# A depthwise convolution over eight token phases instead of four

### Which function is being tuned?

```python
D_MODEL, SEQ, D_FF, CONV_A_WIDTH = 1024, 2048, 2816, 31

def conformer_conv_mixer(x, buf, w_pw1, b_pw1, w_dw, b_dw, ln_g, ln_b, w_pw2, b_pw2):
    h = x @ w_pw1 + b_pw1                                  # (B,T,2D)
    a, g = jnp.split(h, 2, axis=-1)
    v = a * jax.nn.sigmoid(g)                              # GLU -> (B,T,D)
    c, new_buf = causal_dwconv(v, buf, w_dw)               # 31 taps, one filter per channel
    c = jax.nn.silu(layer_norm(c + b_dw, ln_g, ln_b))
    return c @ w_pw2 + b_pw2, new_buf
```

### Which lines change?

The prompt's tokens are sorted by eight phases of 256 tokens (the inputs are sorted so on the host, as before by four). The relayed v then has 8 phases of 16 channels on the partitions, and one 128 by 32 tap matrix yields two output phases for 16 channels: 4 or 5 steps of 256 columns, twice per item, since an item now holds two phases of half of two chunks. The tap matrices are no longer built by VectorE: the host packs them (`wtaps`, float32), eight DMAs of GpSimd's queue cast them to bf16 in DRAM (`tb`) in the first SwiGLU block, and SP loads one [128, 1280] set per item into four slots. The convolution's output has phases and channels mixed on the partitions, so the eviction and the SiLU run in two halves of 256 columns with their own bias, the LayerNorm sums use a selection matrix, and the SiLU's result goes into two slots of the weight ring (`zs`), from where eight DMAs for each pair of phases and half bring it to channel order in `XN`. The pair sums for the LayerNorm move from GpSimd to VectorE. The last chunk's v is written to DRAM in two parts.

```diff
-PH = 4
+PH = 8
 PW = SEQ // PH
-JTAPS = [9, 9, 8, 8]
+PAIRS = 4
+JTAPS = [5, 5, 5, 4]
-DG_SLOTS = 3
+HEAD = 6 * PW
+DG_SLOTS = 4
 ...
+def conv_part(i):
+    q, k = CONV_ITEMS[i]
+    return (k // 2, k % 2) if q == 0 else (k % 4, k // 4)
 ...
     for mp in range(4):
         yield "pw2", mp
+    for half in range(2):
+        yield "zs", half
     yield from ffn(1)
 ...
                     yield from self.pair_done(f, j0 + jp + 1, NT - 1)
+                    if f == 0:
+                        yield "cast_taps", (gi - 1) * 4 + jp // 2
 ...
+    def z_relay(self, q, c):
+        if c == 6 and q > 0:
+            yield "z_relay", q, 0
+        elif c == 9:
+            if q == 0:
+                yield "z_relay", q, 0
+            yield "z_relay", q, 1
 ...
             yield "conv", i, b
-            if 3 <= i + 2 < NITEM:
-                yield "taps", i + 2
+            if DG_SLOTS <= i + 3 < NITEM:
+                yield "taps", i + 3
 ...
+            if i % 2 == 0 and i > 0:
+                yield "ln_pair", i - 1
 ...
                 yield from self.ln_scalar(lq, lc)
+                yield from self.z_relay(lq, lc)
 ...
             if ti == 3:
                 self.nbanks = 6
+                for half in range(2):
+                    yield "refill", ("zs", half), ("z_relay", PAIRS - 1, half)
 ... TensorE: conv
-                for j in range(n):
-                    for g in range(4):
-                        mm = e.matmul(psum[32 * g:32 * g + 32, b, :], DGW[:, sl * 4 + g, j, :],
-                                      V4[:, c * 4 + g, VPAD - j:VPAD - j + PW],
-                                      start=(j == 0), stop=(j == n - 1), tile_position=(0, 32 * g))
+                for h in range(2):
+                    for j in range(n):
+                        for g in range(4):
+                            mm = e.matmul(psum[32 * g:32 * g + 32, b, h * PW:(h + 1) * PW], DGW[:, sl * 8 + h * 4 + g, j, :],
+                                          V8[:, (2 * cp + h) * 8 + half * 4 + g, VPAD - j:VPAD - j + PW],
+                                          start=(j == 0), stop=(j == n - 1), tile_position=(0, 32 * g))
 ... TensorE: pw2
-                first = [freed.get(b)] + [ln_silued.at("samples") if q == PH else ln_silued.at(q * KC + KC - 1) for q in PW2_NEEDS[ti]]
+                for q in PW2_NEEDS[ti]:
+                    first += [ln_silued.at("samples")] if q == PAIRS else [z_in[q][0].at(7), z_in[q][1].at(7)]
 ... ScalarE: evict
-                e.activation(out=cslot(i), in_=psum[:, b, :], func=AF.Identity, bias=ccol(C_BDW + CONV_ITEMS[i][1]), scale=1.0)
+                for h in range(2):
+                    e.activation(out=half_cols(cslot(i))[:, h, :], in_=psum[:, b, h * PW:(h + 1) * PW], func=AF.Identity,
+                                 bias=ccol(C_BDW8 + (2 * cp + h) * 2 + half), scale=1.0)
 ... ScalarE: z_silu
-                    e.activation(out=XN[:, c, q * PW:(q + 1) * PW], in_=cslot(i), func=AF.Silu, bias=ccol(C_LNB + c),
-                                 scale=ccol(C_LNG + c))
+                    for x in new(z_in[q - 1][half].at(7) if q else pw1ed.at(KC - 1, NT - 1)):
+                        e.wait_ge(*x)
+                    for h in range(2):
+                        c = 2 * cp + h
+                        e.activation(out=zs_part(half)[:, c, :], in_=half_cols(cslot(i))[:, h, :], func=AF.Silu,
+                                     bias=ccol(C_LNB8 + c * 2 + half), scale=ccol(C_LNG8 + c * 2 + half))
 ... VectorE: taps (GpSimd's add of ln_square, the same sum, goes)
-                e.tensor_tensor(
-                    out=DGW32[:, sl * 4:sl * 4 + 4, 0:n, :],
-                    in0=MASK32..., in1=WQP..., op=ALU.bitwise_and).then_inc(*taps_built.up(i))
+            elif what == "ln_pair":
+                e.tensor_tensor(out=CBB[:, i % 4, :], in0=cslot(i - 1), in1=cslot(i), op=ALU.add)
 ... GpSimd
+            elif what == "cast_taps":
+                e.dma_start(out=tb[4 * k:4 * k + 4].rearrange("i p m -> (i p) m"),
+                            in_=wtaps[4 * k:4 * k + 4].rearrange("i p m -> (i p) m"))
 ... SP
+            elif what == "taps":
+                for x in new(taps_cast[i // 4].at(0), convolved.at(i - DG_SLOTS) if i >= DG_SLOTS else None):
+                    e.wait_ge(*x)
+                e.dma_start(out=DG[:, sl, :], in_=tb[i]).then_inc(*taps_in[sl].up(i))
+            elif what == "z_relay":
+                for x in new(ln_silued.at(last, 1)):
+                    e.wait_ge(*x)
+                for g in range(4):
+                    for ph in range(2):
+                        p0, t0 = 32 * g + 16 * ph, (2 * q + ph) * PW
+                        e.dma_start(out=XN[half * 64 + g * 16:half * 64 + g * 16 + 16, :, t0:t0 + PW],
+                                    in_=zs_part(half)[p0:p0 + 16]).then_inc(*z_in[q][half].up(2 * g + ph))
 ... SP: relay_in
-                for q in range(PH):
-                    e.dma_start(out=V4[32 * q:32 * q + 32, c * 4:c * 4 + 4, VPAD:VW], in_=vbc[q]).then_inc(*relay_in[c].up(q))
+                for q in range(PH):
+                    e.dma_start(out=V8[16 * q:16 * q + 16, c * 8:c * 8 + 8, VPAD:VW], in_=vbc[q]).then_inc(*relay_in[c].up(q))
```

More of the change, by code:

```diff
@@ L45 @@
 C_WCB = 352
-C_ID32 = 376
+C_SEL = 376
 C_EPS_RMS = 408
 C_EPS_LN = 409
-NCONST = 416
-PH = 4
-PW = SEQ // PH
-JTAPS = [9, 9, 8, 8]
-JOFF = [0, 9, 18, 26]
-NTAP = 34
-VPAD = 8
+C_BDW8 = 416
+C_LNG8 = 432
+C_LNB8 = 448
+NCONST = 464
+PH = 8
+PW = SEQ // PH
+PAIRS = 4
+QW = 2 * PW
+JTAPS = [5, 5, 5, 4]
+NTAP = 5
+TAPW = 8 * NTAP * 32
+VPAD = 4
 VW = VPAD + PW
-NG = D // 32
-DG_SLOTS = 3
+NG = D // 16
+HEAD = 6 * PW
+DG_SLOTS = 4
 NSLOT = 6
@@ L102 @@
 FINAL = 6
-CONV_ITEMS = [(q, c) for q in range(PH) for c in range(KC)]
+CONV_ITEMS = [(q, k) for q in range(PAIRS) for k in range(KC)]
 NITEM = len(CONV_ITEMS)
+def conv_part(i):
+    q, k = CONV_ITEMS[i]
+    return (k // 2, k % 2) if q == 0 else (k % 4, k // 4)
 class Signal:
@@ L651, in emit @@
     consts_in = landing("consts_in")
-    taps_in = landing("taps_in")
+    taps_cast = [landing("taps_cast%d" % k) for k in range(8)]
+    taps_in = [landing("taps_in%d" % s) for s in range(DG_SLOTS)]
     x_in = {(ti, j): landing("x_in%d_%d" % (ti, j)) for ti in range(NT) for j in range(X_PIECES[ti])}
@@ L658, in emit @@
     relay_out = [landing("relay_out%d" % c) for c in range(KC)]
+    relay_head = landing("relay_head")
+    z_in = [[landing("z_in%d_%d" % (q, half)) for half in range(2)] for q in range(PAIRS)]
     relay_in = [landing("relay_in%d" % c) for c in range(KC)]
@@ L793, in ln_banks, with half_cols, pair_quarters, zs_part @@
         return (6, 7) if q % 2 == 0 else (4, 5)
+    def half_cols(cols):
+        return cols.rearrange("p (h t) -> p h t", h=2)
+    def pair_quarters(i):
+        return cpair(i).rearrange("p a (h t) -> p (a h) t", h=2)
+    def zs_part(half):
+        return WR[:, SLOT["zs", half], :].rearrange("p (c t) -> p c t", c=KC)
+    def last_phases(ti):
+        t0 = TILES[ti][0]
+        return [q for q in range(PH) if t0 <= (q + 1) * PW - 4 < t0 + prompt_part(ti)]
+    def v_end(c, ti):
+        return v_made.at(c, ti, "samples" if ti == NT - 1 else last_phases(ti)[-1])
     def t_of(c):
@@ L889, in tensor @@
                 freed[bg] = sigmoided.at(c, ti)
[L890 removed]
+                freed[ba] = v_end(c, ti)
             elif what == "conv":
                 i, b = a
[L893 to L895 removed]
+                cp, half = conv_part(i)
+                sl, n = i % DG_SLOTS, JTAPS[CONV_ITEMS[i][0]]
+                early = new(freed.get(b), taps_in[sl].at(i), relay_in[2 * cp].at(PH - 1), relay_in[2 * cp + 1].at(PH - 1))
                 for x in early[:-1]:
                     e.wait_ge(*x)
[L898 to L905 removed]
+                for h in range(2):
[4 more added lines that the diff above has]
+                                          start=(j == 0), stop=(j == n - 1), tile_position=(0, 32 * g))
+                            if h == 0 and j == 0 and g == 0:
+                                for x in early[-1:]:
+                                    mm._wait_ge(*x)
                 mm.then_inc(*convolved.up(i))
[L907 removed]
+                freed[b] = evicted.at(i, 1)
             elif what == "ln_sum":
@@ L911, in tensor @@
                 s1b, s2b = ln_banks(q)
-                early = new(*((freed.get(s1b), freed.get(s2b)) if c == 0 else ()), ln_squared.at(i))
+                early = new(*((freed.get(s1b), freed.get(s2b)) if c == 0 else ()), sel_set.at(0), ln_squared.at(i),
+                            ln_paired.at(i) if c % 2 else None)
                 for x in early:
@@ L917, in tensor @@
                         continue
-                    for g in range(4):
-                        mm = e.matmul(psum[32 * g:32 * g + 32, bk, :], ONES[:, 0:32], mv[:, i % 4, :],
-                                      start=(c == c_first), stop=(c == KC - 1), tile_position=(0, 32 * g))
```

(109 more changed lines are left out.)

84 lines of the change are left out of this document (49 added, 35 removed).

### What did one profiled run look like?

How to read it: one execution, slowest core, us unless ns; L and a number is a source line. 1 busy time by engine, 2 the same in 40 slices (tenths; PEclk the granted TensorE clock), 3 DMA queues, 4 the chain that set the end, 5 groups by cost and what they waited for, 6 DMA issues and landing times.

```text
span 2355.5 us, 33650 instructions; the slowest of 8 cores (2352.4 to 2355.5 us)
## 1 busy us (share of the span) xinstructions
PE 2329.0 (99%) x14183; PEld 1294.3 (55%) x14183; DVE 940.6 (40%) x1611; ACT 579.8 (25%) x1029; POOL 450.6 (19%) x450
## 2 busy tenths in 40 slices
PE   7999999999999999999999999999999999999998
PEld 3555555555545555555555555555555555555554
DVE  3342332463687242332452323225655634224227
ACT  4301101342575101001331010114322420110124
POOL 2200000430674000000430000005200610000005
PEclk9999999999999999999999999999999999999999
DMA  9242323247302232323243233221423144223223
GB/s 201 48 52 36 45 28 42 31 71 171 71 2 37 32 50 36 45 28 44 29 50 37 32 45 44 37 36 19 56 37 38 19 54 51 31 37 47 33 30 144
DMA packets 189239, 116.45 MB, mean 49 GB/s; under 512 B 12320, under 2 KB 186560, under 8 KB 189088
## 3 DMA queue, kind: packets, MB, share of 16 engines
q0 software_dynamic: 170048, 90.66, 29.9%
q1 hardware_dynamic: 18496, 22.78, 3.2%
q10 hardware_dynamic: 544, 0.85, 0.1%
HBM read 183.29 MB, written 14.88 MB: 84 GB/s over the span
## 4 chain that ended last, share of the span: by engine, by line
PE 96%; DMA 2%; DVE 1%; ACT 1%; POOL 0%; issue 0%; DVEq 0%; SPq 0%; POOLq 0%; ACTq 0%
PE ps L812 93%; PE ps L900 2%; DMA arena<-xT 1%; DVE arena L1136 1%; PE ps L919 0%; DMA arena<-vb 0%; DMA vb<-arena 0%; ACT L1011 0%; POOL arena L1311 0%; ACT arena L1011 0%; POOL arena L756 0%; POOL arena L1302 0%; ACT ps L1015 0%; POOL arena L1365 0%; DVEq L1434 0%
## 5 line engine op out<-in xcount | busy, mean ns | idle before, releaser
L812 PE MATMUL ps<-arena 128*128 128x412 bf16 (+1 forms) x12850 | 2244.9, 338 | 4.3 <-DMA arena<-ffn_w_gate 1.7
L812 PEld LDWEIGHTS ps<-arena 128*128 128x128 bf16 x12850 | 1253.7, 98 | 995.8 <-DVE arena L1136 6.3
L1143 DVE TENSOR_TENSOR arena<-arena,ps 128x412 bf16<-128x412 f32 (+1 forms) x440 | 256.7, 584 | 925.0 <-ACT arena L1030 924.9
L1030 ACT ACTIVATE arena<-ps 128x412 f32<-128x412 f32 (+1 forms) x440 | 226.6, 515 | 1344.8 <-PE ps L812 1342.4
L1151 DVE SCALAR_TENSOR_TENSOR arena<-ps,arena 128x412 f32<-128x412 f32 (+1 forms) x480 | 281.2, 586 | 248.9 <-PE ps L812 248.5
L1338 POOL TENSOR_TENSOR arena<-arena 128x412 f32<-128x412 f32 (+3 forms) x222 | 236.3, 1065 | 181.5 <-ACT arena L997 168.2
L1136 DVE SCALAR_TENSOR_TENSOR arena<-arena,ps 128x412 bf16<-128x412 f32 (+2 forms) x272 | 165.4, 637 | 72.5 <-ACT ps L1015 72.3
L997 ACT ACTIVATE arena<-arena 128x412 f32<-128x412 f32 (+1 forms) x254 | 136.1, 547 | 175.8 <-DVE arena L1151 116.2
L1302 POOL DMA_DIRECT2D arena<-ffn_w_gate x43 | 38.0, 884 | 635.7 <-PE ps L812 635.7
L1302 POOL DMA_DIRECT2D arena<-ffn_w_down x48 | 41.1, 862 | 590.6 <-PE ps L812 590.6
L1302 POOL DMA_DIRECT2D arena<-ffn_w_up x43 | 38.1, 885 | 187.2 <-PE ps L812 187.2
(11 more groups left out here) (72 smaller groups left out, 433.3 us busy)
## 6 DMA issues: line engine op xcount, KB each, us to landing
arena<-ffn_w_gate POOLq DMA_DIRECT2D x43, 512.0 KB, 7.5
arena<-ffn_w_up POOLq DMA_DIRECT2D x43, 512.0 KB, 9.3
arena<-ffn_w_down POOLq DMA_DIRECT2D x32, 512.0 KB, 8.7
yT<-arena SPq DMA_DIRECT2D x16, 412.0 KB, 3.3
arena<-ffn_w_down POOLq DMA_DIRECT2D x16, 384.0 KB, 7.1
arena<-a_w_pw POOLq DMA_DIRECT2D x12, 512.0 KB, 11.9
arena<-b_w_in POOLq DMA_DIRECT2D x12, 512.0 KB, 9.1
vb<-arena SPq DMA_DIRECT2D x8, 512.0 KB, 5.1
```

The source lines that it names most:

```text
L812: mm = e.matmul(psum[:, b, 0:w], lhs, rhs, start=(k == 0), stop=(k == len(terms) - 1))
L1030: e.activation(out=ST[:, s, 0:w], in_=psum[:, bg, 0:w], func=AF.Silu)._wait_ge(*must(produced.at(f, j, ti))).then_inc(*silued.up(f, j, ti))
L1143: e.tensor_tensor(out=HB[:, jj, t0:t0 + w], in0=ST[:, s, 0:w], in1=psum[:, bu, 0:w], op=ALU.mult)._wait_ge(*must(silued.at(f, j, ti))).the ...
```

### How fast was the old version?

| what | before |
|---|---|
| device time, the three runs | 2357.26, 2616.98, 2638.26 us |
| the profiled execution: device time | 2357.17 us |
| the profiled execution: span of the slowest core | 2355.5 us (all cores 2352.4 to 2355.5) |
| mean granted TensorE clock, of full speed | 0.997 to 0.998 on every core |
| busy share PE, DVE, ACT, POOL | 99%, 40%, 25%, 19% |
| PE in the chain of waits that ended last | 96% |
| first and last weight load of the convolution (line 900) | 602.3 and 686.0 us |
| second projection's remaining tiles: start of the first | 692.3 us |

### What was expected?

TensorE was taken to bound the convolution, busy 19.89 of 20 us. From 2357 us, minus 28 for fewer columns, plus 10 for ScalarE and 5 for stalls, gives 2344 us; range 2329 to 2360 in 8 of 10 cases.

### Faster or slower?

Slower: a run takes 1.0% more time than it did.

The kernel is slower by 1%: the ratio to the kernel before is 1.0105, 95% interval 1.0081 to 1.0130. The kernel after takes 2383.1 us, the kernel before some 2358 us.

The account below looks back on a forecast made before the run.

Parts of the forecast that it names:

- I charge 5 us of stalls for both: In the convolution and second projection: TensorE stalls for the new relay and the tap loads queued behind it, 5 us.
- a lead of 9 us: Before the second projection: the first pair's 16 relay DMAs need some 9 us before it may start.
- The issue time: On SP, for the new relay: issuing one DMA takes 0.42 us, landing at best 2.4.
- The gain of 28 us: TensorE's convolution matmuls: 0.56 of the columns, 64.4 us to 36 if the array keeps its pace, so 28 us less.
- ScalarE's 10 us: In the convolution: ScalarE, with evictions and SiLUs in halves, sets the pace, taking 10 us of the gain away.
- 18 us of ScalarE against 14 of TensorE: Per 20 us of convolution: TensorE would shrink to about 14, ScalarE grow from 14.79 to near 18.
- The estimate of 13 us more work on ScalarE: Convolution evictions and SiLUs cut in two: 0.2 us for each, 64 times, or 13 us more on ScalarE.
- The casts: Casts of the taps in the first SwiGLU block: should fit beside its weights; no cost in the sum.
- The sentence on the other side: Relay, tap loads and ScalarE chain: some 10 us in four pairs, 25 more lost, 2394 us; over 2% slower 0.04.

### Why was the prediction wrong?

The forecast was 2344 us, faster by 13; measured were 2383.1 us, slower by about 25. The main cause: the change put the convolution's tap matrices and the SiLU's results on DMAs that SP issues one after the other, and TensorE waits for them. With the relay (the DMAs that bring the SiLU's result to channel order) and all tap loads but the first four left out, the kernel took 2354.6 us, 28.5 us less than with them.

- **The step that failed** was the term "I charge 5 us of stalls for both", the relay and the tap loads. They cost 28.5 us: 18.8 for the relay and the tap load behind it (2364.3 us with the relay alone left out), 9.7 for the remaining tap loads. The mechanism was named, and even a lead of 9 us for the 16 DMAs of the first pair of phases; it was then priced as if TensorE had other work in that time. It had 5.6 us of it (SiLU done at 653.3 us, projection reached at 658.9, relay landed at 666.7). A DMA's delay costs what exceeds the distance, in time, between producer and consumer in the program's order; that order was in the kernel: three items of the convolution.
- **The issue time** was taken from the v relay's DMAs, 0.42 us each. The new relay, from one part of the on-chip memory to another, takes 0.60 us each, for 64 KB as for 256 KB (0.61), and the first pair's 16 took 11.4 us. With the same bytes in 16 DMAs instead of 64 the kernel took 2376.2 us, 6.9 less.
- **What was not looked for** was what SP issues ahead of the tap loads. The first load inside the stage stood behind two stores, one in rows of 120 bytes; TensorE waited 8.0 us for it, and 1.5 us with the stores moved behind the second projection (2379.8 us, 3.3 less, which is not clear of noise).
- **Half clock** was not in the sum. Around waits of 8 us the granted clock was 0.72 and 0.83 in stretches of 20 us, and 40 matmuls took 2.32 us instead of 1.28. Against the run that had neither these DMAs nor halves on ScalarE and kept full clock in the stage, the convolution took 2.7 us more (42.0 against 39.3) and the LayerNorm sums 1.1 (17.6 against 16.5); with 4.8 us in the larger matmuls of the whole execution, some 8 us were lost so. One long wait was not needed for it: with the stores moved, the 40 matmuls behind a wait of 1.5 us took 2.32 us all the same.
- **The gain of 28 us** from 0.56 of the columns was near: the matmuls went from 64.4 to 42.0 us, and to 39.3 us in that run at full clock, 25.1 less.
- **ScalarE's 10 us**, charged because the halves would let ScalarE set the pace, came near what the halves cost: with evictions and SiLUs whole again, and no DMA to wait for, the kernel took 8.2 us less (2354.6 to 2346.4), some 6.8 by the ratios to the kernel before. But the term was smaller than its own working: 18 us of ScalarE against 14 of TensorE, in each of some four such stretches of the convolution's 84 us, is an estimate of 16 us rather than 10. And TensorE's waits for the LayerNorm sums came to 17.4 us without any DMA in the way, where it had waited 2.0 us before the change; 12.4 of them stayed with ScalarE whole, and that part was not in the sum. The estimate of 13 us more work on ScalarE came out at 13.0 (its two groups went from 46.0 to 59.0 us). The Trainium skill, on the page "ScalarE: Activation LUTs", section "What ACT_TABLE_LOAD costs", gives 280 ns and 0.833 ns a column for an activation with a bias per partition, 93 ns more with a scale of that kind too. An estimate by that is that two halves cost 0.28 and 0.37 us over a whole. This case's trace nearly agrees (466 against 681 ns, 590 against 807 ns, that is 0.25 and 0.37 us before overlap).
- **The casts** fitted beside the first SwiGLU block's weights, as said: TensorE has no wait there from 100 to 500 us.

With the measured terms, 25 us gained and 28.5 lost to the DMAs, half clock behind them included, the kernel before's 2358 us become about 2361; the LayerNorm waits without DMAs, 15.4 us more than before, bring it to 2377. Of some 6 us that are left to the measured 2383.1, about 3 show as a lower clock in the run without DMAs too: its convolution took 40.2 us and its LayerNorm sums 16.9, against 39.3 and 16.5, and 562 projection matmuls from 600 to 766 us took 99.4 us, 1.6 more than at the 174 ns each of the run at full clock. The rest was not found. The sentence on the other side had the right mechanism, relay, tap loads and ScalarE chained, though the relay stopped TensorE for long only in the first pair and the last; it got 4 in 100 for over 2% slower, and the range of 2329 to 2360 us left no room for half of it. Within 2%, given 94 in 100, held, on the other side of the kernel before.

What stays open: what holds the 12.4 us of LayerNorm waits that remain with neither DMAs nor halves. The length of the chain from eviction to sums is one reading; a longer lead of the sums wasn't tried.

### What carries over to other kernels?

When a change moves data from an engine's direct write to a DMA, set two times side by side before summing: the time from the producer's end to the landing of the last piece (count times issue time, then landing), and the time until the consumer is reached; the difference is the stall, and a consumer that the change brings closer makes it larger. Then read the engine that issues the DMAs as one more engine with a list of its own: what stands ahead of the first urgent load, and which waits does the list itself sit in. When TensorE was full before, new waits can also cost half clock behind them, here some 8 us. And the gain of a smaller matmul stage is capped by what feeds TensorE: with no DMA to wait for, 25 us less work gave some 4 us here, and some 11 once ScalarE's halves were whole again.

### What did the runs show of the hardware?

- SP's time to issue a DMA did not grow with its bytes: 0.60 us for 64 KB and 0.61 us for 256 KB within the on-chip memory, a median of 0.35 us for a tap load of 320 KB from DRAM. The Trainium skill, on the page "DMA: Bandwidth & Descriptors", section "Issuing engines are not separate DMA queues", calls the sequencer's time to initiate a DMA usually small relative to the DMA itself. Here the count decides: one issue took 0.60 us against a landing of 2.4, but 16 in a row took 11.4.
- A 320 KB load issued right behind a store of 1,024 rows of 120 bytes and one of 240 KB took 9.3 us to land, and 4.0 us with the two stores moved away; the median of these loads in the stage was 4.2.
- Matmuls of 256 columns, four side by side with their own weight load each, lose little against 512: 39.3 us for 1216, in the run with neither the DMAs nor ScalarE's halves, is 32 ns each, against 59 ns for 512 columns (64.4 us for 1088).
